# A decoder layer on eight cores: plain fp32 key products and x read once

**Profile.** How to read it: one execution, slowest core, us unless ns; L and a number is a source line. 1 busy time by engine, 2 the same in 40 slices (tenths; PEclk the granted TensorE clock), 3 DMA queues, 4 the chain that set the end, 5 groups by cost and what they waited for, 6 DMA issues and landing times.

```text
span 971.9 us, 10749 instructions; the slowest of 8 cores (963.6 to 971.9 us)
## 1 busy us (share of the span) xinstructions
PE 851.3 (88%) x3834; PEld 563.1 (58%) x3834; DVE 847.5 (87%) x1086; ACT 578.5 (60%) x828; POOL 11.4 (1%) x7
## 2 busy tenths in 40 slices
PE   2767879999798889989999789998987999989986
PEld 1545656787455457878875456555544555545553
DVE  6888888778989999988989889988989988879887
ACT  1311212544454555647776599877876877978773
POOL 0000000000000000000000000000004000000000
PEclk9988777788799999999999989999999999999999
DMA  9999999996999999999999999999999999999993
GB/s 278 328 327 334 339 335 340 339 334 214 325 346 342 329 328 335 329 347 342 335 336 341 343 332 342 343 337 337 339 342 335 342 339 346 343 332 343 344 335 107
DMA packets 46778, 317.89 MB, mean 327 GB/s; under 512 B 5283, under 2 KB 5605, under 8 KB 9856
## 3 DMA queue, kind: packets, MB, share of 16 engines
q1 hardware_dynamic: 45074, 311.32, 94.4%
q10 hardware_dynamic: 1651, 5.89, 2.0%
HBM read 316.40 MB, written 0.52 MB: 326 GB/s over the span
## 4 chain that ended last, share of the span: by engine, by line
DMA 45%; DVE 29%; PE 16%; ACT 5%; issue 4%; SPq 0%; DVEq 0%; ACTq 0%
DMA ring<-w_stream 25%; PE ps L1156 16%; DVE wL L851 12%; DMA ring<-w_ada_t 11%; DMA more<-w_stream 9%; DVE ring L859 7%; DVE wLmore L851 4%; ACT wH L594 3%; ACT u2f L796 1%; DVE wsum L1001 0%; DVE kA L954 0%; DVE uL L906 0%; DVE zL L1035 0%; DVE tmp L950 0%; DVE yc L1133 0%
## 5 line engine op out<-in xcount | busy, mean ns | idle before, releaser
L851 DVE TENSOR_TENSOR wL<-ring,wH 128x1024 fp32r<-128x1024 f32 (+1 forms) x230 | 269.2, 1212 | 68.9 <-ACT wH L594 68.0
L594 ACT ACTIVATE wH<-ring 128x1024 fp32r<-128x1024 f32 (+1 forms) x230 | 231.0, 1045 | 130.1 <-DMA ring<-w_stream 101.0
L859 DVE CUSTOM_DVE_ANT_0 ring<-ring,csil 128x2048 f32<-128x2048 f32 x96 | 218.2, 2286 | 13.4 <-DMA ring<-w_ada_t 12.3
L1156 PE MATMUL ps<-uH,wH 128*128 128x512 f32 x208 | 94.9, 456 | 45.3 <-DVE uL L906 24.6
L1156 PE MATMUL ps<-uH,wL 128*128 128x512 f32 x208 | 93.0, 447 | 0.0
L1156 PE MATMUL ps<-uL,wH 128*128 128x512 f32 x208 | 92.7, 446 | 0.0
L851 DVE TENSOR_TENSOR wLmore<-ring,wHmore 128x1024 fp32r<-128x1024 f32 x68 | 85.2, 1301 | 6.9 <-ACT wHmore L594 6.4
L1156 PEld LDWEIGHTS ps<-uH,wH 128*128 128x128 f32 x208 | 45.3, 218 | 64.8 <-issue 31.3
L851 DVE TENSOR_TENSOR wLmore<-more,wHmore 128x1024 fp32r<-128x1024 f32 x64 | 75.1, 1220 | 6.0 <-ACT wHmore L594 5.9
L597 ACT ACTIVATE uH<-tmp,mod 128x512 fp32r<-128x512 f32 x16 | 11.6, 723 | 114.3 <-DVE tmp L901 114.3
L1156 PE MATMUL ps<-wHmore,u2H 128*66 128x512 f32 x176 | 72.1, 409 | 6.1 <-DVE wLmore L851 6.1
(11 more groups left out here) (218 smaller groups left out, 1489.4 us busy)
## 6 DMA issues: line engine op xcount, KB each, us to landing
ring<-w_stream SPq DMA_DIRECT2D x140, 1024.0 KB, 15.4
ring<-w_ada_t SPq DMA_DIRECT2D x96, 1024.0 KB, 12.2
more<-w_stream SPq DMA_DIRECT2D x48, 1024.0 KB, 20.9
ring<-w_first SPq DMA_DIRECT2D x8, 912.0 KB, 13.8
xk<-x_t SPq DMA_DIRECT2D x16, 256.0 KB, 13.7
xn<-x_nat ACTq DMA_DIRECT2D x4, 1024.0 KB, 11.2
ring<-w_stream SPq DMA_DIRECT2D x2, 512.0 KB, 19.5
out<-outf SPq DMA_DIRECT2D x2, 256.0 KB, 2.1
```

Source lines behind the costliest of these rows:

```text
L594: A_(split_half(i)[0][:, 0:size], raw, ACT.Copy).then_inc(S["w_hi"], 1)
L851: V.tensor_tensor(lo[:, 0:size], raw, hi[:, 0:size].bitcast(F32), ALU.subtract)\
L859: V.tensor_tensor_reduce(out=slot[:], in0=slot[:], in1=csil[:], scale=1.0, scalar=0.0, op0=ALU.mult, op1=ALU.add, accum_out=mod[:, i:i + 1])\
L1156: return nc.tensor.matmul(out_, lhsT, rhs, start=first, stop=last, skip_group_check=True)
```

**Starting point.**

| | us |
|---|---|
| time before, median of 3 runs | 980.23 |
| lowest and highest | 971.68 and 997.45 |
| span of the profiled execution, slowest core (core 4) | 971.9 |
| busy in that span: TensorE, VectorE, ScalarE | 851.3, 847.5, 578.5 |

**Task.**

```python
u = x * (1.0 + sc1) + sh1                 # sh1, sc1, g1, sh2, sc2, g2 = split(silu(c) @ w_ada + b_ada, 6)
proj = u @ w_in                           # 2048 -> GLA q, k, v, gate, low-rank decay; attention q, k, v
gq, gk, gv, gr, glr, aq, ak, av = split_sizes(proj, IN_SIZES)
log_a = jax.nn.log_sigmoid(glr @ w_gla_gate + b_gla_gate) / GLA_TAU
o_g = gla_chunked(gq * GLA_DK ** -0.5, gk, gv, log_a)     # 4 heads, causal gated linear attention
o_g = rms_norm(o_g) * gla_norm_g * silu(gr)
o_a = dilated_attention(rotary(aq), rotary(ak), av)       # 8 heads, three dilated causal windows
y = concat(o_g, o_a) @ w_out
x = layer_norm(ALPHA * x + (1 + g1) * y, ln1_g, ln1_b)
u = x * (1 + sc2) + sh2
a, g = split(conv_b + causal_conv3(u @ w_up, conv_w), 2)  # 5632 + 5632 columns
y = (silu(g) * a) @ w_down
x = layer_norm(ALPHA * x + (1 + g2) * y, ln2_g, ln2_b)
```

**Modification.** x is read once, in natural order, in five column parts on SyncE's queue, and stays in place; four TensorE transposes per tile of the width turn it into a bank of PSUM, and one ScalarE activation makes `u` in fp32 from there, with scale and shift. The first stage's and the key stage's products are single plain fp32 products on the raw weights, which arrive in four buffers of their own (`wK`, laid over the split buffers); no key weight is split. The first stage makes two attention heads, the key stage six. `FILL` puts 31 instead of 18 modulation blocks before and between the key products and 2 instead of 15 into the query stage.

```diff
-FIRST_HEADS = 3
+FIRST_HEADS = 2
...
-X_RING = 3
+K_RING = 4
+X_PARTS = ((0, 1), (1, 4), (4, 8), (8, 12), (12, 16))
...
+KEY_HALVES = FIRST_HALF["q", 0]
...
-    [3, 4, 0, 1, 4, 0, 0, 2, 1, 0, 0, 3]
-    + [1, 0, 0, 0, 0, 0, 1, 1]
-    + [2, 0, 1, 0, 0, 2, 1, 0]
+    [2, 2] + [1, 2, 2, 3, 2, 2, 2, 3, 2, 3, 2, 3]
+    + [2, 0, 0, 0, 0, 0, 0, 0]
+    + [0, 0, 0, 0, 0, 0, 0, 0]
     + [0] * 8
-    + [0, 0, 0, 1, 0, 0, 1, 0, 0, 0, 0, 1, 1, 0, 1, 1]
+    + [0] * 16
...
+    base += [("x", 0), ("turn", 0)]
+    parts_at = {lo - 1: c for c, (lo, hi) in enumerate(X_PARTS)}
     for k in range(KT):
-        base += [("x", k), ("ada", SHIFT1 + k)]
-        if k:
-            base.append(("ulow", k - 1))
-        base += [("ada", SCALE1 + k), ("u", k)]
+        base += [("ada", SHIFT1 + k), ("ada", SCALE1 + k), ("u", k)]
+        if k in parts_at:
+            base.append(("x", parts_at[k]))
         if k:
             base.append(("mm", FIRST_HALF["first", k - 1]))
+        if k < KT - 1:
+            base.append(("turn", k + 1))
         if k == 1:
             base.append(("tables", 0))
-    base += [("ulow", KT - 1), ("mm", FIRST_HALF["first", KT - 1])]
+    base.append(("mm", FIRST_HALF["first", KT - 1]))
...
+        (5, 0): [("kevac", 6), ("rot", 4), ("swap", 5)], (5, 1): [("rot", 5), ("swap", 6)]}
...
-    plan, split = [], 0
+    plan, key, split = [], 0, KEY_HALVES
     for step, i in base:
         ahead = AHEAD if FIRST_HALF["ua", 0] <= i < tail else W_RING
+        while step == "mm" and key < min(i // 2 + 2, KEY_HALVES // 2):
+            plan.append(("wk", key))
+            key += 1
...
+    wK = [sb(f"wK{s}", [P, SLOT], F32, at=split_at + 4 * s * SLOT) for s in range(K_RING)]
...
-    uH, uL = over("uH", [P, KT, T], F32R, 0), over("uL", [P, KT, T], F32R, 32)
+    xn, u = over("xn", [P, TT, D], F32, 0), over("u", [P, KT, T], F32, 32)
...
+                    lo, hi = X_PARTS[item[1]]
+                    sp.dma_start(xn[:, :, lo * P:hi * P], x_nat[:, TT * lo * P:TT * hi * P]
+                                 .rearrange("p (s f) -> p s f", s=TT)).then_inc(x_in[item[1]], 16)
+                    continue
+                if item[0] == "wk":
+                    b = item[1]
+                    if b >= K_RING:
+                        sp.wait_ge(S["w_used"], 2 * (b - K_RING) + 2)
+                    source, size = (w_first[b], 2 * FIRST_W) if b < KT // 2 else (w_stream[b - KT // 2][:, 0:SLOT], SLOT)
+                    sp.dma_start(wK[b % K_RING][:, 0:size], source).then_inc(key_in[b % K_RING], 16)
...
-                    raw, size = raw_half(i)
                     act.wait_ge(*((S["last_in"], 16) if i == len(HALVES) - 1 else block_ready(("w", i // 2))))
-                    if W_BEFORE[i] is not None:
+                    if i < KEY_HALVES + W_RING:
+                        act.wait_ge(S["w_used"], key_block_used(i))
+                    elif W_BEFORE[i] is not None:
                         act.wait_ge(S["w_used"], W_BEFORE[i] + 1)
-                    A_(split_half(i)[0][:, 0:size], raw, ACT.Copy).then_inc(S["w_hi"], 1)
+                    A_(split_half(i)[0][:], raw_half(i), ACT.Copy).then_inc(S["w_hi"], 1)
                 elif step == "u":
-                    act.wait_ge(S["uf_ready"], i + 1)
-                    A_(uH[:, i, :], tmp4[:, i % 2, :], ACT.Identity, bias=mod[:, SHIFT1 + i:SHIFT1 + i + 1])\
-                        .then_inc(S["uh_ready"], 1)
+                    act.wait_ge(S["mod_step"], 2 * i + 2)
+                    act.wait_ge(S["turned"], i + 1)
+                    A_(u[:, i, :], bank(X_BANK), ACT.Identity, scale=sc1p[:, i:i + 1],
+                       bias=mod[:, SHIFT1 + i:SHIFT1 + i + 1]).then_inc(S["u_ready"], 1)
...
-                    for to, of in ((uwH, uH), (uwL, uL)):
-                        A_(to[:], of[:, :, 0:Q].bitcast(F32), ACT.Copy).then_inc(S["uw_ready"], 1)
+                    act.wait_ge(S["u_ready"], KT)
+                    A_(uwH[:], u[:, :, 0:Q], ACT.Copy).then_inc(S["uwh_ready"], 1)
...
-                elif step == "x_nat":
-
-                    act.wait_ge(S["w_used"], used_up("ka", AH - 1))
-                    act.wait_ge(S["uw_ready"], 2)
-                    act.dma_start(xn[:, i, :], x_nat[:, i, :]).then_inc(S["xn_in"], 16)
...
-                    xs = xk[:, k % X_RING, :]
-                    dve.wait_ge(x_in[k % X_RING], 16 * (k // X_RING + 1))
-                    if k >= 2:
-                        dve.wait_ge(S["ul_ready"], k - 1)
-                    V.scalar_tensor_tensor(out=tmp4[:, k % 2, :], in0=xs, scalar=mod[:, SCALE1 + k:SCALE1 + k + 1],
-                                           in1=xs, op0=ALU.mult, op1=ALU.add).then_inc(S["uf_ready"], 1)
-                elif step == "ulow":
-                    k = i
-                    dve.wait_ge(S["uh_ready"], k + 1)
-                    V.scalar_tensor_tensor(out=uL[:, k, :], in0=tmp4[:, k % 2, :],
-                                           scalar=mod[:, SHIFT1 + k:SHIFT1 + k + 1],
-                                           in1=uH[:, k, :].bitcast(F32), op0=ALU.add, op1=ALU.subtract)\
-                        .then_inc(S["ul_ready"], 1)
+                elif step == "window":
+                    dve.wait_ge(S["uwh_ready"], 1)
+                    V.tensor_tensor(uwL[:], u[:, :, 0:Q], uwH[:].bitcast(F32), ALU.subtract)\
+                        .then_inc(S["uwl_ready"], 1)
...
+                if h < KEY_HALVES:
+                    w = key_half(h)
+                    pe.wait_ge(key_in[h // 2 % K_RING], 16 * (h // 2 // K_RING + 1))
+                else:
+                    hi, lo = split_half(h)
+                    pe.wait_ge(*low_ready(h))
                 if what == "first":
 
-                    pe.wait_ge(S["ul_ready"], i + 1)
+                    pe.wait_ge(S["u_ready"], i + 1)
                     ends = (i == 0, i == KT - 1)
                     if i == 0:
                         pe.wait_ge(S["silu_c"], 1)
                     for b in range(GH + FIRST_HEADS):
-                        cols = slice(b * P, (b + 1) * P)
-                        three(bank(b), hi[:, cols], lo[:, cols], uH[:, i, :], uL[:, i, :], *ends)
-
-                    cols = slice((GH + FIRST_HEADS) * P, FIRST_W)
-                    last = three(bank(7, RANK), hi[:, cols], lo[:, cols], uH[:, i, :], uL[:, i, :], *ends)
+                        mm(bank(b), w[:, b * P:(b + 1) * P], u[:, i, :], *ends)
+
+                    last = mm(bank(GLR_BANK, RANK), w[:, (GH + FIRST_HEADS) * P:FIRST_W], u[:, i, :], *ends)
                 elif what == "ka":
                     if part == 0:
-                        pe.wait_ge(S["ka_ready"], i - FIRST_HEADS + 1)
+                        if i == FIRST_HEADS + 2:
+                            pe.wait_ge(S["glr_ready"], 1)
+                        else:
+                            pe.wait_ge(S["ka_ready"], i - 1 if i < FIRST_HEADS + 2 else i - 2)
                     for kk in range(8):
                         k = 8 * part + kk
-                        cols = slice(kk * P, (kk + 1) * P)
-                        last = three(bank(KA_BANK[i]), hi[:, cols], lo[:, cols], uH[:, k, :], uL[:, k, :],
-                                     k == 0, k == KT - 1)
+                        last = mm(bank(KA_BANK[i]), w[:, kk * P:(kk + 1) * P], u[:, k, :], k == 0, k == KT - 1)
...
+                elif step == "turn":
+                    if i == 0:
+                        pe.wait_ge(S["eye_in"], 16)
+                    else:
+                        pe.wait_ge(S["u_ready"], i)
+                    for c, (lo, hi) in enumerate(X_PARTS):
+                        if i == lo:
+                            pe.wait_ge(x_in[c], 16)
+                    for s in range(TT):
+                        last = nc.tensor.transpose(ps[:, X_BANK, s * P:(s + 1) * P], xn[:, s, i * P:(i + 1) * P], ident[:])
+                    last.then_inc(S["turned"], 1)
...
-            "x_t": np.ascontiguousarray(xo.T.reshape(KT, P, T).transpose(1, 0, 2)),
-            "x_nat": np.ascontiguousarray(tiles(xo)),
+            "x_nat": np.concatenate([tiles(xo)[:, :, lo * P:hi * P].reshape(P, -1) for lo, hi in X_PARTS], axis=1),
```

More of the change, by code:

```diff
@@ L140, in make_plan @@
     between = {
[L141 to L144, removed]
+        (0, 0): [("logits", 0)], (0, 1): [("l_abs", 0)], (1, 0): [("l_exp", 0), ("kevac", 2)],
+        (1, 1): [("l_log", 0)], (2, 0): [("la", 0), ("kevac", 3)], (2, 1): [("swap", 0)],
+        (3, 0): [("kevac", 4), ("rot", 0), ("swap", 1)], (3, 1): [("rot", 1), ("swap", 2), ("window", 0)],
+        (4, 0): [("kevac", 5), ("rot", 2), ("swap", 3)], (4, 1): [("rot", 3), ("swap", 4)],
+        (5, 0): [("kevac", 6), ("rot", 4), ("swap", 5)], (5, 1): [("rot", 5), ("swap", 6)]}
     for j in range(FIRST_HEADS, AH):
@@ L154, in make_plan @@
             base.append(("kevac", AH - 1))
[L155 to L160, removed]
+            base.append(("swap", AH - 1))
+        if part in (0, 2):
```

(71 more changed lines are left out.)

**Predicted.** The prediction took the kernel to be bound nearly everywhere by its stream of about 318 MB. With 22 us won (12.4 and 9.7) and about 20 given back, it forecast 971 us, range 950 to 993.

**Outcome.** New time over old: 1.0184, so slower.

| | before | after |
|---|---|---|
| time, median, us | 975.95 (4 runs) | 990.44 (4 runs) |
| ratio, with its 95% interval | 1 | 1.0184 (1.0129 to 1.0239) |
| span of the profiled execution, us | 971.9 | 987.8 |
| bytes of all queues, MB | 317.89 | 313.66 |

The medians take in every run, while the ratio compares only fast runs, those in which the cores of neither die showed a longer span at a lower granted clock, so it is not the quotient of the medians. The kernel reads 4.2 MB less and is 1.8% slower. First the page after, in the lines that answer to the earlier trace rows: the modulation dots and x, which now comes once, on SyncE's queue; and the busiest group of the new products.

The account below looks back on a forecast made before the run.

Parts of the forecast that it names:

- The price of a plain fp32 product: Key stage: one fp32 product of 512 columns was estimated at 1.1 us with loads overlapped.
- the length of the key stage: Key stage: 96 plain fp32 products were to take 105 us, where 240 fp32r products took about 69 us.
- its end: Key stage: products and a stream of 39 MB or 115 us were to end near together, at some 260 us.
- the length of the query stage: Query stage: 90 to 100 us expected, with 69 us of stream left there.
- the balance made from these: Whole kernel: 22 us won, about 20 given back, as the hole moves from key stage to query stage.
- the idle stream given back: Query stage: the stream, even with its ring filled ahead, was to idle for 15 to 25 us.
- a ring filled ahead: Query stage: the stream's ring was to be filled ahead, yet the stream would still idle for 15 to 25 us.
- the length that the query stage had before: Query stage of the kernel before: taken as 125 us, with VectorE busy for 116 us and TensorE for 107.
- the saved read of x: Second copy of x: four blocks, 4.19 MB, removed; at 337 GB/s worth 12.4 us.
- the 9.7 us of idle stream around the key products: Around the key products: 9.7 us of lost stream time, which modulation blocks filling the key stage can win.
- The way to the other side: Key stage: clock near 0.78, 1.3 us a product, TensorE-bound, ending about 20 us later: 1,000 us; slower by over 2% 0.21.

**Why the prediction was wrong.**

It forecast 971 us, a little faster or the same; the kernel became 1.8% slower, with medians of 990.44 against 975.95 us.

**The main cause.** The key stage became 38 us longer (70.3 to 107.8 us). The first stage ended 6.5 us earlier and the query stage behind gave back only 12 us (112.6 to 100.0), so the history products that follow (x with the attention weights), from which everything runs at the pace of the weight stream, began at 367.5 and not 348.7 us. The key stage grew because TensorE sets it, busy for 107.75 of 107.8 us: 96 plain fp32 products at 1.05 us, 101 us, where 80 products made from three fp32r products each took 80 x 0.79 = 63 us. Of the 38 us, 16 x 0.79 = 13 come from the sixth head that moved there and 96 x (1.05 - 0.79) = 25 from the higher price of a plain product. Two runs show it from both sides. In the kernel before, 150 more fp32r products in the key stage, with nothing else changed, made that stage end 36 us later and the kernel 4.4% slower; the query stage took back 1 us of it. In the changed kernel with the modulation put back where it was, leaving out half of the key products took the time from 988.79 to 961.43 us.

**The second bound at the same place.** Neither half of the change can be blamed alone. Putting only the modulation back left 988.79 us, since TensorE still held the key stage. Leaving out only half of the key products left 986.61 us: the key products ended at 237.5 us, but the query weights came behind 31 modulation blocks, and the query stage grew to 125.5 us. The two together gave 961.43 us. The placing fits the longer products, in that both end at about 267 us, but it cannot shorten them, and behind them the stream has too little to bring.

**Step by step.** The price of a plain fp32 product (1.1 us forecast, 1.05 measured), the length of the key stage (105 us of products against 101), its end ("some 260 us" against 267) and the length of the query stage (90 to 100 us against 100) held. The Trainium skill says in "FP8 and Floating Point Precision", section "TensorE Precision Notes", that true fp32 takes four passes through the array; the traces agree, 1.05 us against 0.262 for an fp32r product at the same granted clock of 0.81.

What failed is the balance made from these, which was kept in idle time of the stream: 22 us won (12.4 for x no longer read twice, 9.7 for the idle stream around the key products) against 15 to 25 us of new idle time in the query stage. Its terms, one by one:

First, the idle stream given back: "15 to 25 us" was forecast, 46 us measured, against 11 before: 31 in the query stage, 12 in the first history products behind it and 3 in the key stage. The forecast took a query stage of 90 to 100 us, less 69 us of blocks, less a ring filled ahead. But the stream brought 241 GB/s x 100 us = 24.1 MB there, 23 blocks of 1.05 MB where the stage takes in 22, so next to nothing of the time went into filling the ring, and the idle time behind the stage was not forecast at all.

Second, the length that the query stage had before. It was read as 125 us, from 223.7 us on, which made 90 to 100 us look like 25 to 35 us given back. But key products ran until 236.0 us; the stage itself lasted 112.6 us, and only 12 us came back. That the 100 us came out all the same does not bear out the step from 125. A count of the stages would have shown the gap: some 260 us plus 90 to 100 is 350 to 360 us for the start of the history products, against 348.6 before, so by the forecast's own numbers they began later, not earlier.

Third, the saved read of x: 12.4 us were forecast, on the ground that the stream was busy at 0.99 where the second copy came in. With 2.95 MB of that copy left out of the kernel before, 8.7 us by the same count, the time fell by 0.2%, 1.7 us, and the query stage by 0.8 us. The stream was nearly always busy there, but VectorE was too (105 of 112.6 us), so bytes taken away came back as idle stream. As a reading of where the 12.4 us went in the changed kernel this is an inference: there the read vanished from a stage in which the stream idled for 31 of 100 us. This loss is not added to the first one: bytes that shorten no stage are part of the 46 us.

Of the 9.7 us of idle stream around the key products, all but about 3 were won, as forecast: the stream's share in the key stage is 0.97, and the idle time came back behind it.

The way to the other side was named: a key stage bound by TensorE at a clock near 0.78, with 1.3 us a product and 1,000 us in all, and over 2% slower had a chance of 0.21. The granted clock was 0.79 and TensorE did hold the stage. But it did so at 1.05 us a product, close to the 1.1 us with which the forecast expected no loss.

**What the idle stream says.** Take the idle stream from the key stage to the first history products, less the 11 us of the kernel before, less the bytes not brought. The changed kernel: 46 - 11 - 12 = 23 us slower by this count, 18 measured (1.84%). With the modulation put back: 43 - 11 - 12 = 20, measured 19. With only half of the key products left out: 40 - 11 - 12 = 17, measured 17. With both: 13 - 11 - 12 = 10 faster, measured 9. This is bookkeeping and names no cause, but it agrees with the times within 5 us: for a change like this one the question is whether it makes the stream wait.

**Left open.** Whether some placing between the two would have been better was not tried; the runs say only that neither of these two helps while the products take 101 us. How much the key buffers laid over the split buffers cost is not separated either: the first query split waited 13.7 us for the key products, until 250.9 us. TensorE later stood idle for 5 us, until 279 us, before a split that waited first for its weight block and then for modulation dots on VectorE. Why the query stage still takes 100 us with 13 dots fewer was not tested; TensorE was busy for 93 of them.

**What to carry to other kernels.**

In a kernel that a stream bounds over its whole length, find the point from which it runs at the stream's pace to the end, and forecast when that point is reached: in this kernel a key stage made 37 us longer, with the stream standing ready, shortened the next stage by 1 us, so the ring of five buffers carried next to nothing from one stage to the next. Take the length of a stage from its first and last product: a cut 12 us off made the query stage look like a reserve. Work moved off a stage is only worth something if that stage then gets shorter; look at the second busiest engine before counting saved bytes as time. Before three reduced products are replaced by one full one, compare their prices, here 0.79 us for the three and 1.05 us for the one, on the engine that holds the stage.

**What the runs showed of the hardware.**

A plain fp32 product of 512 columns (weights 128 x 128) stands in the trace as two records, each with a weight load of its own, 0.525 us apart at a granted clock of 0.81, while their listed durations of about 0.7 us overlap; the spacing of the weight loads, not the duration, is the price. Neither kind of product kept the full clock when it filled TensorE: fp32r showed 0.81 from 185 to 220 us before, plain fp32 0.81 from 185 to 245 us after, and in the run with the modulation put back it was 0.85 over the key stage.
